# Decoder trunk on one core: halved level products, moved mean and variance sums, and single-pass output projections

**Profiler page.** The page is one execution under the profiler, slowest core; times in us unless marked ns, Lnnn a source line. Parts: engine busy times, 40 slices in busy tenths (PEclk is TensorE's granted clock), DMA queues, the critical chain, the costliest instruction groups (busy, mean ns, idle before and its releaser), DMA issues.

```text
span 1981.8 us, 28014 instructions
## 1 busy us (share of the span) xinstructions
PE 1859.7 (94%) x10607; PEld 1573.6 (79%) x10607; DVE 1386.5 (70%) x1994; ACT 977.8 (49%) x999; POOL 49.7 (3%) x67
## 2 busy tenths in 40 slices
PE   5999999798999999999979699999999999999996
PEld 2888777587889999877858588888888788888885
DVE  3448979324646464898922479898989798989896
ACT  3433442303424363344230277676767676767674
POOL 2000110000000000011000000000000000000000
PEclk8999999898999999999989799999999999999998
DMA  8755464233876444556422369798989798989892
GB/s 347 266 199 175 171 243 169 84 136 125 299 266 220 167 157 163 175 183 248 150 70 100 127 260 381 308 375 312 369 316 358 296 366 319 356 328 369 318 363 107
DMA packets 66774, 482.71 MB, mean 244 GB/s; under 512 B 7553, under 2 KB 7553, under 8 KB 8769
## 3 DMA queue, kind: packets, MB, share of 16 engines
q1 hardware_dynamic: 63360, 458.76, 62.0%
q10 hardware_dynamic: 2592, 17.83, 2.3%
q0 software_dynamic: 672, 4.18, 0.6%
HBM read 468.00 MB, written 12.73 MB: 243 GB/s over the span
## 4 chain that ended last, share of the span: by engine, by line
PE 78%; DVE 17%; ACT 2%; issue 2%; DMA 1%; SPq 0%; DVEq 0%; ACTq 0%
PE bank L509 77%; DVE big L1609 9%; DMA ring<-in_stream 1%; PE bank L884 1%; DVE big L1667 1%; DVE attb L1625 1%; DVE ring_lo L1444 1%; DVE attb L1667 0%; DVE qkv L1667 0%; ACT big_r L989 0%; ACT big L1196 0%; DVE tmp L1587 0%; DVE qkv L1678 0%; DVE tmp L1586 0%; PE bank L637 0%
## 5 line engine op out<-in xcount | busy, mean ns | idle before, releaser
L1434 DVE TENSOR_TENSOR w_lo<-ring,w_hi 128x2048 fp32r<-128x2048 f32 x266 | 597.3, 2288 | 72.1 <-ACT w_hi L977 69.4
L977 ACT ACTIVATE w_hi<-ring 128x2048 fp32r<-128x2048 f32 x266 | 498.3, 1917 | 38.4 <-PE bank L509 38.3
L509 PE MATMUL bank<-h,ring 128*128 128x264 f32 x1280 | 295.1, 387 | 0.2
L509 PE MATMUL bank<-w_hi,tok_hi 128*128 128x512 f32 x704 | 281.4, 400 | 3.8 <-issue 2.9
L509 PEld LDWEIGHTS bank<-h,ring 128*128 128x128 f32 x1280 | 239.8, 190 | 50.8 <-issue 7.4
L509 PE MATMUL bank<-w_lo,tok_hi 128*128 128x512 f32 x704 | 276.2, 392 | 0.0
L509 PE MATMUL bank<-w_hi,tok_lo 128*128 128x512 f32 x704 | 275.7, 392 | 0.0
L509 PE MATMUL bank<-big_r 128*128 128x264 f32 x736 | 215.5, 293 | 22.0 <-DVE ring_lo L1444 8.4
L509 PE MATMUL bank<-big_r,ring_lo 128*128 128x264 f32 x736 | 211.3, 287 | 0.0
L1609 DVE SCALAR_TENSOR_TENSOR big<-ubuf,par,big 128x256 f32<-128x256 f32 x480 | 209.2, 510 | 1.7 <-DVE scratch L1408 1.4
L1444 DVE TENSOR_TENSOR ring_lo<-ring,big_r 128x2048 fp32r<-128x2048 f32 x57 | 130.4, 2291 | 95.5 <-ACT big_r L989 95.1
(11 more groups left out here) (286 smaller groups left out, 2446.3 us busy)
## 6 DMA issues: line engine op xcount, KB each, us to landing
ring<-in_moe SPq DMA_DIRECT2D x266, 1024.0 KB, 6.4
ring<-in_stream SPq DMA_DIRECT2D x169, 1024.0 KB, 4.9
big<-in_state_h ACTq DMA_DIRECT2D x4, 1024.0 KB, 4.9
out_hs<-big ACTq DMA_DIRECT2D x4, 1024.0 KB, 4.8
attb<-in_state_h ACTq DMA_DIRECT2D x2, 1024.0 KB, 4.8
qkv<-in_state_h ACTq DMA_DIRECT2D x2, 1024.0 KB, 8.2
out_hs<-attb ACTq DMA_DIRECT2D x2, 1024.0 KB, 5.9
out_hs<-qkv ACTq DMA_DIRECT2D x2, 1024.0 KB, 4.4
```

Source lines behind the costliest of these rows:

```text
L509: return nc.tensor.matmul(out, lhsT, rhs, start=start, stop=stop)
L977: act.activation(w_hi[:, n % SPLIT_RING, :], ring[:, at % RING, :], ACT.Copy).then_inc(m_hi, 1)
L1434: dve.tensor_tensor(w_lo[:, n % SPLIT_RING, :], ring[:, at % RING, :], w_hi[:, n % SPLIT_RING, :].bitcast(fp32), ALU.subtract).then_inc(m_ ...
```

**Old kernel.**

- median of 3 runs: 1983.47 us (1983.42 to 1986.92)
- the profiled execution: 1983.56 us, span 1981.8 us
- TensorE matmuls busy: 1859.7 us (94%)
- VectorE busy: 1386.5 us (70%)
- ScalarE busy: 977.8 us (49%)
- DMA read: 468.00 MB, 243 GB/s over the span with the writes
- chain that ended last: PE 78%, DVE 17%, ACT 2%, issue 2%, DMA 1%

**Task.**

```python
def trunk(x, c, s_hgrn, s_conv, P):
    ...
    for l in range(DEPTH):
        ...
        z = h @ P['w_in'][l]
        zq, zf, zi, zg, za, zb, gate_a, gate_b = jnp.split(z, IN_SPLITS, axis=-1)
        ...
        o, s_out = gla_chunked(heads(q, HG_DK), heads(k, HG_DK), heads(zi.astype(f32), HG_DV),
                               heads(logf, HG_DK), s_hgrn[l].astype(f32))
        ...
        y_a = o @ P['w_hg_out'][l]
        u = za * jax.nn.sigmoid(zb)
        v, buf = causal_depthwise_conv(u, s_conv[l], P['conv_w'][l], P['conv_b'][l])
        v = jax.nn.silu(layernorm(v, P['conv_ln_g'][l], P['conv_ln_b'][l]))
        y_b = v @ P['w_conv_out'][l]
        mixed = jax.nn.sigmoid(gate_a) * y_a + jax.nn.sigmoid(gate_b) * y_b
        x = x + g1 * (mixed @ P['w_o'][l])
        h2 = rmsnorm(x, P['norm2_g'][l]) * (1 + sc2) + sh2
        ...
```

**Patch.** The levels below the first multiply only the second half of each pair of spans as the moving operand (64 columns instead of 128), take two banks instead of four, and copy half as many elements. `mu` comes after gate tile 2 instead of 1, `var` after 5 instead of 3, and SiLU after gate tile 6 instead of after the last, tile by tile. `yb` and `wo` are computed in split form: their weights go through `split_high` and `split_low` with a ring of three buffers for the high halves, their inputs are halved by VectorE, tile by tile, and the first four output tiles of each run at once in `project_four`, the rest one by one. In layer 0 two slots of the dense mixer instead of three are halved in the residual's loop.

```diff
@@ -59,8 +59,9 @@
     STAGES[min(25 + 2 * _u, 30)] = STAGES.get(min(25 + 2 * _u, 30), []) + [("ot", _u)]
 STAGES[30].append(("hs",))
 CONV_STEPS = [0] * 8 + [8] * 7 + [5, 3, 4, 8] + [9] * 3 + [6] * 8 + [3, 8]
-STAGE_BANKS = {"att": 4, "vt": 4, "kt": 4, "s0": 2, "o": 4, "s1": 2, "kvs": 1, "kv": 4, "os": 1, "ot": 1, "hn": 1, "hs": 1}
-MU_AFTER, VAR_AFTER = 1, 3
+ATT_BANKS = [4] + 7 * [2]
+STAGE_BANKS = {"vt": 4, "kt": 4, "s0": 2, "o": 4, "s1": 2, "kvs": 1, "kv": 4, "os": 1, "ot": 1, "hn": 1, "hs": 1}
+MU_AFTER, VAR_AFTER, SILU_AFTER = 2, 5, 6
 MROWS = 32
 MPARTS = 4
 CAP = 128
...
@@ -288,6 +292,11 @@
               [n * SLOT_W for n in range(3)] + [4 * KT * T + n * SLOT_W for n in range(2)]]
 
         FQI_HI = [big_r[:, at:at + SLOT_W] for at in (4 * KT * T, KT * T + SLOT_W, KT * T)]
+        OUT_HI = [qkv_r[:, 0:SLOT_W], qkv_r[:, KT * T:KT * T + SLOT_W], big_r[:, 5 * KT * T:5 * KT * T + SLOT_W]]
+        YB_HI = tmp_r[:, 2 * KT * T:3 * KT * T].rearrange("p (k t) -> p k t", t=T)
+        YB_LO = qkv_r[:, 2 * KT * T:3 * KT * T].rearrange("p (k t) -> p k t", t=T)
+        MIX_HI = tmp_r[:, 0:KT * T].rearrange("p (k t) -> p k t", t=T)
+        MIX_LO = tmp_r[:, KT * T:2 * KT * T].rearrange("p (k t) -> p k t", t=T)
         H1_LO = tmp_r[:, KT * T:2 * KT * T].rearrange("p (k t) -> p k t", t=T)
         H_HI = big_r[:, 3 * KT * T:4 * KT * T].rearrange("p (k t) -> p k t", t=T)
         HID_HI = qkv_r[:, 0:FT * T].rearrange("p (j t) -> p j t", t=T)
...
@@ -412,6 +423,10 @@
         def high_halves(n):
 
             i = SPLIT_INDEX[n]
+            for l in range(LAYERS):
+                m = i - SPLIT_BASE["out", l]
+                if 0 <= m < OUT_SLOTS:
+                    return OUT_HI[m % 3], SPLIT_SLOTS[i - 3] + 2 if m >= 3 else None
             if FFN_BASE <= i < FFN_BASE + MOE_SLOTS:
                 r = i - FFN_BASE
                 return HI[r % HI_RING], SPLIT_SLOTS[i - HI_RING] + 2 if r >= HI_RING else None
...
@@ -445,6 +460,11 @@
                 return [as_kt(X1)[:, t, :] for t in range(KT)]
             s0f = s0b[:, :, :].rearrange("p a n -> p (a n)")
             return [att_f[:, t * T:(t + 1) * T] for t in range(KT - 1)] + [s0f[:, 0:T]]
+
+        def second_half(buf, n):
+
+            m = SPANS[n - 1]
+            return buf.rearrange("p (n a m) -> p n a m", a=2, m=m)[:, :, 1, :]
 
         def as_kt(flat):
             return flat.rearrange("p (k t) -> p k t", t=T)
...
@@ -600,14 +620,14 @@
                     ins = mm(ps[:, 0:T], ones[:, :], squares, k == 0, k == KT - 1)
                 ins.then_inc(psum_full, 1)
 
-            def project_four(names, hi, lo, tiles_ready):
+            def project_four(names, hi, lo, ready, tiles_ready):
 
                 outs = [open_use(name) for name in names]
                 slot0, w = divmod(at["block"], SLOT_BLOCKS)
                 assert w == 0
                 at["block"] += 4 * KT
                 for k in range(KT):
-                    pe.wait_ge(s_h, tiles_ready + k)
+                    pe.wait_ge(ready, tiles_ready + k)
                     for i, ps in enumerate(outs):
                         n = slot0 + i // TILE_SLOTS
                         if k == 0 and i % TILE_SLOTS == 0:
...
@@ -643,13 +663,18 @@
                     pe.wait_ge(s_qv, l + 1)
                 else:
                     pe.wait_ge(s_xl, 7 * l + n)
-                for b in range(4):
+                width = P if n == 0 else P // 2
+                for b in range(ATT_BANKS[n]):
                     ps = open_use(("att", l, n, b))
-                    for s in range(4):
-                        hd, c = divmod(4 * b + s, NCH)
+                    for s in range(HC // ATT_BANKS[n]):
+                        hd, c = divmod(HC // ATT_BANKS[n] * b + s, NCH)
                         tok = slice(c * CH, (c + 1) * CH)
-                        a, w = (K, Q) if n == 0 else (as_kt(Xb[n % 2]), as_kt(Xb[n % 2]))
-                        ins = mm(ps[:, s * P:(s + 1) * P], a[:, hd, tok], w[:, hd, tok])
+                        if n == 0:
+                            pair = K[:, hd, tok], Q[:, hd, tok]
+                        else:
+                            both = as_kt(Xb[n % 2])[:, hd, tok]
+                            pair = both, second_half(both, n)
+                        ins = mm(ps[:, s * width:(s + 1) * width], *pair)
                     ins.then_inc(psum_full, 1)
 
             def decayed_keys(l):
...
@@ -771,16 +796,15 @@
                     if t == VAR_AFTER:
                         pe.wait_ge(s_sq, l + 2)
                         feature_sum(("var", l), as_kt(DEC))
-                for t in range(KT):
-                    if t == 0:
-                        pe.wait_ge(s_yb, l + 1)
-                    project(("yb", l, t), SBZ)
-                pe.wait_ge(s_mix, l + 1)
-                for t in range(KT):
-                    project(("wo", l, t), GA)
+                project_four([("yb", l, t) for t in range(4)], YB_HI, YB_LO, s_ybh, KT * l + 1)
+                for t in range(4, KT):
+                    split_project(("yb", l, t), YB_HI, YB_LO, KT)
+                project_four([("wo", l, t) for t in range(4)], MIX_HI, MIX_LO, s_mixh, KT * l + 1)
+                for t in range(4, KT):
+                    split_project(("wo", l, t), MIX_HI, MIX_LO, KT)
                 tile_sum(("n2", l), 2 * l)
                 if l == 0:
-                    project_four([("fg", 0), ("fu", 0), ("fg", 1), ("fu", 1)], H_HI, h_lo, KT + 1)
+                    project_four([("fg", 0), ("fu", 0), ("fg", 1), ("fu", 1)], H_HI, h_lo, s_h, KT + 1)
                     between(("fu", 1))
                     for j in range(2, FT):
                         split_project(("fg", j), H_HI, h_lo, KT)
...
@@ -1180,6 +1204,11 @@
                     name = ("gb", l, t)
                     ps = await_use(act, name)
                     freed(act.activation(GB[:, t, :], ps[:, 0:T], ACT.Sigmoid), name)
+                    if t == 4:
+                        for n in range(3):
+                            act.wait_ge(s_ssout[n], stores_before(l + 1, n))
+                    if t in (4, 5):
+                        split_high(SPLIT_BASE["out", l] + t - 3)
                     if t == MU_AFTER:
                         ps = await_use(act, ("mu", l))
                         freed(act.activation(row[:, 0, :], ps[:, 0:T], ACT.Copy, scale=1.0 / D), ("mu", l))
...
@@ -1189,20 +1218,23 @@
                         act.activation(as_kt(DEC), SBZ, ACT.Square).then_inc(s_sq, 1)
                     if t == VAR_AFTER:
                         inverse_root(("var", l), row[:, 1, :], s_rstd)
+                    if t == SILU_AFTER:
+                        for u in range(KT):
+                            act.wait_ge(s_lnn, 4 * l + u // 2 + 1)
+                            act.activation(SBZ[:, u, :], SBZ[:, u, :], ACT.Silu, bias=par_of("lnb", l)[:, u:u + 1],
+                                           scale=par_of("lng", l)[:, u:u + 1]).then_inc(s_yb, 1)
                 own_read(("gb", l, KT - 1))
                 act.sem_inc(s_sgr, 1)
-                act.wait_ge(s_lnn, l + 1)
-                for t in range(KT):
-                    ins = act.activation(SBZ[:, t, :], SBZ[:, t, :], ACT.Silu, bias=par_of("lnb", l)[:, t:t + 1],
-                                         scale=par_of("lng", l)[:, t:t + 1])
-                ins.then_inc(s_yb, 1)
+                split_high(SPLIT_BASE["out", l] + 6)
                 act.wait_ge(s_mix, l + 1)
                 for n in range(3):
                     act.wait_ge(s_ssout[n], stores_before(l + 1, n))
                 act.wait_ge(s_csout, 32 * (l + 1))
                 for t in range(KT):
-                    if l == 0 and t >= 5:
-                        split_high(FFN_BASE + t - 4)
+                    if t < 2:
+                        split_high(SPLIT_BASE["out", l] + 7 + t)
+                    if l == 0 and t in (3, 4):
+                        split_high(FFN_BASE + t - 2)
                     tile_square(2 * l, t)
                 inverse_root(("n2", l), row[:, 0, :], s_rstd)
                 if l == 0:
...
@@ -1617,13 +1649,20 @@
 
                     if 1 <= n < 7:
                         level_exponents(n + 1)
-                    for b in range(4):
+                    if n > 0:
+                        own_read(("att", l, n - 1, ATT_BANKS[n - 1] - 1))
+                    for b in range(ATT_BANKS[n]):
                         name = ("att", l, n, b)
                         ps = await_use(dve, name)
-                        if n > 0:
-                            own_read(("att", l, n - 1, b))
-                        ins = dve.copy_predicated(attb[:, 4 * b:4 * b + 4, :], bc(masks[:, n, :], 1, [P, 4, P]),
-                                                  ps[:, :].rearrange("p (a n) -> p a n", a=4))
+                        if n == 0:
+                            ins = dve.copy_predicated(attb[:, 4 * b:4 * b + 4, :], bc(masks[:, n, :], 1, [P, 4, P]),
```

(53 more changed lines are left out.)

**Forecast.** TensorE was taken to bound the output projections, VectorE the levels and convolution ahead of them. 22 + 28 + 8 - 20 + 3 = 41 us saved gave 1942 us, leaned to 1946, range 1931 to 1960.

**Effect.** The edit saved 1.6% of the run time.

| | before | after |
|---|---|---|
| median, measured together | 1983.68 us | 1952.6 us (1951.6 to 1953.78, 4 runs) |
| ratio | | 0.984, 95% interval 0.9823 to 0.9857 |
| span of the profiled execution | 1981.8 us | 1952.0 us |
| VectorE busy | 1386.5 us | 1433.1 us |
| layer 0: end of convolution to dense mixer | 113.3 us | 94.8 us |

The change saves 31 us (1.6%). The last two rows are differences of TensorE's start times in the traces: in layer 0 from the `mu` sum (357.57 before, 358.11 after) to the first dense matmul (470.86, 452.87), in layer 1 from the same sum (999.39, 983.72) to the first transposes for the experts (1108.26, 1077.07). They hold 18.5 and 15.5 us less, 34 in all; the convolution of layer 0 ended 0.5 us later than before, and another 2.3 us are lost between the two stretches, so that not all of the 34 reaches the end.

The account below looks back on a forecast made before the run.

Parts of the forecast that it names:

- The order: Around the convolution's end: a gate tile fills TensorE's wait and SiLU moves ahead; 13 to 15 us a layer, 28 in all.
- the sum was to lose its slow start: Sums behind the convolution wait: with the wait nearly closed they no longer start at the low clock, about 3 us.
- The single passes: Output projections: single-pass matmuls every 0.12 us make a tile 2.88 us instead of 3.56; over 32 tiles 22 us less.
- the stalls: Split projections: new waits for halved weight slots, with the clock falling in the gaps, cost 10 us a layer, 20 in all.
- the last two, as 5 and 3 us: Second group of four starts about 5 us late; its last two slots, halved behind residuals, cost 3 us.
- The 3 us for the fewer halvings in layer 0: Tail of layer 0: one halving fewer stands there, which saves 3 us of the stalls.
- The levels: Level copies halve from 2.57 us; four a layer lie on VectorE's chain, some 4 us a layer, 8 in all.
- the allowance: Lean from the summed 1942 us to 1946, since the chain of halvings has more places to wait than counted.

**Why the prediction was right, and where it was wrong.**

The forecast was 1946 us in a range of 1931 to 1960; measured were 1952.6. The direction and most of the mechanism were right: 41 us were summed up, 31 came. The main cause of the measured gain is the order of the work around the mean and variance: with the later sums and the earlier SiLU alone the kernel took 1960.3 us, 23 of the 31 us. One step failed outright, that the halved level copies save 8 us. Below, "the stretch" is the time from the end of the convolution to the dense mixer in layer 0 and to the experts in layer 1: 113.29 and 108.87 us before.

*The order, put at 28 us.* TensorE waited 8.2 us per layer for the convolution and 6.0 us for SiLU. With the order alone, the stretch shrank by 13.7 us in layer 0 (to 99.60) and 12.6 in layer 1 (to 96.23), 26 us; forecast were 13 to 15 a layer. In layer 0, 3.6 us of it are the gate tile that now runs in the wait, 6.0 the wait for SiLU, 2.9 the slow start behind that wait, and 1.1 a faster sum. One detail was off: the sum was to lose its slow start, some 3 us a layer. The wait that is left, 4.62 us, is still long enough for it to start slow (5.43 and 6.64 us for 16 instructions in the changed kernel, 3.72 for the same number in mid-stream); in layer 1 it gained nothing (6.58 us before, 6.52 with the order alone).

*The single passes, put at 22 us before stalls, and the stalls, put at 20 less 3.* The split form takes three single-pass matmuls a block, and ScalarE and VectorE first have to split each weight into a rounded high half and the low half that is left. A single-pass matmul started every 0.12 us, as counted. TensorE now waits 0.4, 4.0 and 2.6 us per layer for VectorE's low halves; the forecast had named the last two, as 5 and 3 us. With the low halves computed for only one block in sixteen the kernel took 1930.1 us, and the stretches were 11.1 and 8.5 us shorter than in the changed kernel; the forecast had priced the halving at 10 a layer. The 3 us for the fewer halvings in layer 0 are there: a wait of 3.26 us in the sum behind `wo` is gone (with the order alone it stayed, 3.27 us), and layer 0 gained 18.5 us against 15.5. The wait of 4.0 us also stands where TensorE had waited 1.8 us for VectorE before `wo`, which the forecast had not counted. So the split form keeps about 8 us where 22 less 20 plus 3 had been forecast: the changed kernel's stretches are 4.8 and 2.9 us shorter than with the order alone.

*The levels, put at 8 us: wrong.* The step took a level copy (the masked copy of the products of one of the eight levels of token pairs) at half of 2.57 us and counted the difference because the chain of waits ran over VectorE. Made alone, the narrow levels moved the end of the convolution by 0.5 us a layer. VectorE was busy 5.8 us less between 134 and 358 us, and waited 5.4 us more, 4.6 of them for TensorE's banks. Three things stood in the step's place.

First, TensorE was as full as VectorE there: before the change it was busy 30.00 of 30 us from 200 to 230 us, VectorE 29.53. It began a level every 11.9 us before (180.43, 192.31, 204.20) and after (181.48, 193.36, 205.25). Its level costs the same at half the width: 32 weight loads, 3.65 us in both, 114 ns each, with matmuls of 3.84 us at 128 columns and 3.79 at 64. The Trainium skill, "TensorE: Matmul & The Clock Gate" (Back-to-back issue gap; LDWEIGHTS), says that the spacing of matmuls is set by weight load and matmul together, and that a load's time goes by its columns; the trace agrees, since the stationary tile kept its 128 columns.

Second, with two banks instead of four each is ready later. Before, VectorE's next instruction began 4.50 us after TensorE began the level (184.93 less 180.43), after the change 4.42 us (185.90 less 181.48): half of the copying is gone, 0.08 us is won, and a wait of 1.00 us stands between the two copies.

Third, the copies of the last two levels write and read runs of 2 and of 1 element and take 1.24 us each instead of 0.73. With runs of 64, which land in the wrong part of each tile, they took 0.7 us, and the kernel still 1952.63 us: the freed time went into a wait of 0.78 us for ScalarE and a slower next instruction. The Trainium skill, "SBUF — State Buffer" (Door 1), tells of lines of 16 bytes, with a penalty for every access that crosses into a new one and full speed from two hits in a line. The trace agrees in that runs of 4 elements were as fast as long ones (two copies in 1.31 us). It differs at 2 and 1: the destination skips as many elements as it writes, so both make two accesses in each line of 16 bytes, and both were slow (2.47 and 2.48 us for two copies). Which operand the short runs slow is not shown.

With full-width levels in the changed kernel the time was 1953.74 us, not to be told from 1952.6.

*The sum.* In the forecast's terms the stretches show 26 us for the order and 8 for the split form, 34 where 33 had been forecast without the levels; 3 us of it were lost outside them. The forecast leaned 4 us towards slower than its sum because the halving might have more places to wait. It had one more, of 0.4 us a layer, so this part of the forecast's closeness is luck: the allowance made up for half of the levels.

*What stays open.* Made alone, the narrow levels measured 4.4 us less (2.4 to 6.6), of which the trace shows 1.0 on their path. In its profiled run 4.1 us lie behind the convolution, where both kernels do the same work and the sum and the projection started slow for a shorter time (the sum 5.26 us instead of 6.64). Likewise the changed kernel lost 2.3 us between the start of the dense mixer and the end of layer 1's convolution (528.5 to 530.9 us), where transposes behind a wait of 2.9 us took 3.34 us instead of 1.97. That these shifts come from where the pauses fall was not tested.

**What to carry to other kernels.**

A chain of waits that runs over one engine doesn't make that engine the only limit: look at the busy time of its partner in the same window before counting what a faster instruction frees, and ask what the partner's step costs at the new size. Filling a wait with work that is ready, and moving a dependent step ahead of the last filler, gave three quarters of this gain with about a dozen lines, while the cheaper matmuls kept 8 us and lost 19.5 to the engine that prepares their operands. Halving the moving side of a matmul is worth little where the stationary side sets the pace.

**What the runs showed of the hardware.**

- Masked copies of 512 float32 elements from PSUM took 0.73 us with runs of 4 or more elements and 1.24 us with runs of 2 or of 1.
- Pairs of float32 weight load and matmul came every 114 ns at 128 moving columns and also at 64.
- A pause of TensorE of 4.0 us cost more than itself: the granted clock was 0.50 of 2.4 GHz for the first 5.65 us behind it and 0.99 after, and the four tiles there took 13.8 us, against 11.8 at 1.00 without the pause.
